# Attention PV product with values as stationary operand, two heads on two column halves, probabilities scaled before they are turned

### Which function is being tuned?

```python
# per branch: A (8 heads of 64, sliding window, sinks), B (8 of 64), M (4 of 128, memory), C (8 of 64, three dilated groups)
p = softmax(mask(q @ k.T * scale))            # A: the sink joins the denominator
o = p @ v                                     # (256, 512) per branch; C: the three groups share one denominator
y = einsum('bsnc,ncd->bsnd', o, w_branch[l])
x = x + einsum('bsnd,de->bse', sigmoid(gate_pre + b_gate) * y, w_out[l])
x = x + square(relu(rms_norm(x, g_mlp[l]) @ w_up[l])) @ w_down[l]
```

### Which lines change?

The values become the stationary operand and the turned probabilities stream, so a head's output arrives turned: rows of the bank are the head's 64 channels, columns the 128 queries. Two heads share one PV item; their matmuls alternate and write partitions 0 to 63 and 64 to 127 of the bank, from columns 0 to 63 and 64 to 127 of the array. M keeps one head of 128 columns per item. A reciprocal of the row sum and a scaling of the probabilities (`pnorm`, VectorE, once per head and block) are put between exp and the transposes. The division at the end becomes a plain copy; the 64 output transposes go, and the branch output is split in one ScalarE and one VectorE instruction of 128x1024. A's sink takes one more column of exp in place of its own small chain. B's heads now come in pairs; A's are paired otherwise, with the layout of its queries (the copy is four instructions in place of two).

```diff
@@ -378,7 +378,7 @@
         dests = {"A": ("qA", "kA"), "M": ("qM", "kM"), "B": ("qB%d" % (hs[0] // 4), "kB%d" % (hs[0] // 4))}.get(branch)
         for g in range(sts[0]["gs"]):
             ds = dests or ("qC%d" % g, "kC%d" % g)
-            cost = 4 * sts[0]["blocks"] * P / 2400 + (0.25 if branch in "AC" else 0.15)
+            cost = 4 * sts[0]["blocks"] * P / 2400 * (2 if branch == "B" else 1) + (0.25 if branch in "AC" else 0.15)
             sc = item("scores", "PE", cost, [o for d in ds for o, _ in plain_turns[d]], sts=sts, g=g,
                       turns=[t for d in ds for _, t in plain_turns[d]])
             sc.opens = len(sts)
...
@@ -392,46 +392,55 @@
                           last_part=masks_of[n_in][-1] if g else None)
                 sc.closed_by.append(mk)
                 masks_of[n_in].append(mk)
+        copies = []
         for st, own in zip(sts, masks_of):
-            i, h, gs, blocks = st["i"], st["h"], st["gs"], st["blocks"]
-            den_free = group_at[i - 2] if i >= 2 else None
-            ex = item("exp", "ACT", act_cost(gs * blocks * P, 1) + 0.2, [own[-1], den_free["onorm"] if den_free else None], st=st, i=i,
-                      tile=own[-1], den_free=den_free["opener"] if den_free else None)
-            st["turns"], copies = [], []
+            gs, blocks = st["gs"], st["blocks"]
+            ex = item("exp", "ACT", act_cost(gs * blocks * P, 1) + 0.2, [own[-1]], st=st, tile=own[-1])
+            nm = item("pnorm", "DVE", 0.2 + dve_cost(gs * blocks * P), [ex], st=st)
+            st["turns"] = []
             free_at = st["pt_before"]["pv"] if st["pt_before"] else None
             for b in range(0, gs * blocks, 4):
                 m = min(4, gs * blocks - b)
-                pt = item("pturn", "PE", 0.06 + 0.108 * m, [ex], st=st, c=b, m=m)
+                pt = item("pturn", "PE", 0.06 + 0.108 * m, [nm], st=st, c=b, m=m)
                 pt.opens = 1
                 pc = item("pcopy", "ACT", act_cost(m * P), [pt, free_at], chain="pcopy", of=pt, st=st, c=b, m=m, pv=free_at)
                 pt.closed_by = [pc]
                 st["turns"].append(pt)
                 copies.append(pc)
-            vs = {"A": ("vA",), "M": ("vM",), "B": ("vB%d" % (h // 4),)}.get(branch, ("vC0", "vC1", "vC2"))
-            pv = item("pv", "PE", 0.22 * gs * blocks, copies + [values_at[v] for v in vs], st=st, pcs=st["turns"], first=st["first"],
-                      k=count("pv"), values=[values_at[v] for v in vs], group=group_at[i])
+        first, i = sts[0], sts[0]["i"]
+        vs = {"A": ("vA",), "M": ("vM",), "B": ("vB%d" % (first["h"] // 4),)}.get(branch, ("vC0", "vC1", "vC2"))
+        pv = item("pv", "PE", 0.22 * first["gs"] * first["blocks"] + 0.2, copies + [values_at[v] for v in vs], sts=sts,
+                  first=first["first"], k=count("pv"), values=[values_at[v] for v in vs], group=group_at[i])
+        for st in sts:
             st["pv"] = pv
-            if st["first"]:
-                pv.opens = 1
-                group_at[i]["opener"] = pv
-            if st["ends"]:
-                extra = []
-                if branch == "A":
-                    k = count("sink")
-                    sd = item("sinkdiff", "DVE", 0.17, [ex], i=i, s0=group_at[i]["s0"], k=k, tile=own[-1])
-                    extra = [item("sinkexp", "ACT", 0.2, [sd], i=i, k=k)]
-                on = item("onorm", "DVE", dve_cost(BW) + 0.3 + (0.2 if branch == "A" else 0), [pv] + extra, i=i, branch=branch, tt=tt,
-                          heads=heads, pv=pv, group=group_at[i], sink=k if branch == "A" else None)
-                group_at[i]["onorm"] = on
-                group_at[i]["opener"].closed_by = [on]
-                outs_at[l, branch, tt] = on
-
+        if first["first"]:
+            pv.opens = 1
+            group_at[i]["opener"] = pv
+        if sts[-1]["ends"]:
+            on = item("oevict", "DVE", dve_cost(BW), [pv, split_at.get(branch)], branch=branch, tt=tt, pv=pv, group=group_at[i])
+            group_at[i]["opener"].closed_by = [on]
+            outs_at[l, branch, tt] = on
+
+    def split_outs(l, branch, dest, order):
+
+        name, c0 = STAT[dest]
+        came = [outs_at[l, branch, tt] for tt in range(TT)]
+        readers = [r for c in range(BW // P) for r in stat_last.get((name, c0 + c), (None, None, []))[2]]
+        k = count("osplit")
+        hi = item("osplit_hi", "ACT", act_cost(BW * TT), came + readers, order=order, branch=branch, c0=c0, name=name, k=k,
+                  groups=[on.a["group"]["opener"] for on in came], readers=max((r.a["n"] + 1 for r in readers), default=0))
+        lo = item("osplit_lo", "DVE", dve_cost(BW * TT), [hi], order=order, branch=branch, c0=c0, name=name, k=k)
+        split_at[branch] = lo
+        for c in range(BW // P):
+            stat_last[name, c0 + c] = (lo, lo, [])
+
+    split_at = {}
     group_at, outs_at, gates_at, mix_of = [], {}, [], {}
 
     def heads_of(l, branch, heads):
         if branch == "A":
-            together = [(h, h + A_H // A_KV) for h in range(A_H // A_KV)]
-        elif branch == "C":
+            together = [(h, A_H // A_KV + (h ^ 1)) for h in range(A_H // A_KV)]
+        elif branch in "BC":
             together = [(h, h + 1) for h in range(0, heads, 2)]
         else:
             together = [(h,) for h in range(heads)]
...
@@ -554,9 +563,7 @@
                 else:
                     if branch not in r_turned:
                         r_turned[branch] = True
-                        for c in range(0, BW // P, 2):
-                            turn(("o", branch), [outs_at[l, branch, tt] for tt in range(TT)], c, 2, P, "r%d" % (a % 2), "split", l=l,
-                                 order=axis[0] - 8.0, from_groups=[outs_at[l, branch, tt] for tt in range(TT)])
+                        split_outs(l, branch, "r%d" % (a % 2), axis[0] - 8.0)
                     j = pieces("w_branch", BW, cg * BW, BW, l, "r%d" % (a % 2), row0=b * BW)
                     mx = item("mix", "DVE", 1.25 if a == 0 else 2.5, [j.last, gated[cg]], i=gated[cg].a["i"], job=j, cg=cg, first=a == 0)
                     mix_of[gated[cg].a["i"]] = mx
...
@@ -798,6 +805,9 @@
 
         def gain_of(a, c, wd=P):
             return g_all[0:wd, a["l"], GCOL[a["gain"]] + c:GCOL[a["gain"]] + c + 1]
+
+        def den_of(st):
+            return den[:, st["top"]:st["top"] + 1]
 
         def top_of(st):
             return neg_top[:, st["top"]:st["top"] + 1]
...
@@ -970,10 +980,11 @@
                                                     ps_d[:, job.j % 2].rearrange("p t (h d) -> p t h d", d=2 * HD)[:, :, :, 0:HD],
                                                     ACT.Copy)
                     elif a["rope"] == "aq":
-                        for tt in range(TT):
-                            split = dict(v=A_KV)
-                            last = nc.scalar.activation(tile[:, tt].rearrange("p (j v d) -> p v j d", d=HD, **split),
-                                                        ps_d[:, job.j % 2, tt].rearrange("p (v j d) -> p v j d", d=HD, **split), ACT.Copy)
+                        to = tile.rearrange("p t (a b v d) -> p v b t a d", b=2, v=A_KV, d=HD)
+                        of = ps_d[:, job.j % 2].rearrange("p t (v a b d) -> p v b t a d", b=2, v=A_KV, d=HD)
+                        for v in range(A_KV):
+                            for b in range(2):
+                                last = nc.scalar.activation(to[:, v, b ^ v], of[:, v, b], ACT.Copy)
                     else:
                         w = job.cn if seg.get("st") else max(g["col"] + g["n"] * g["d"] for g in a["segs"])
                         last = nc.scalar.activation(tile[:, :, 0:w], ps_d[:, job.j % 2, :, 0:w], ACT.Copy)
...
@@ -1036,15 +1047,15 @@
                 elif it.kind == "exp":
                     st = a["st"]
                     act.wait_ge(masked, a["tile"].a["e"] + 1)
-                    if a["den_free"] is not None:
-                        emptied(act, a["den_free"])
-                    p = prob_of(st)[:, 0:st["gs"] * st["blocks"] * P]
-                    nc.scalar.activation(p, p, ACT.Exp, bias=top_of(st), scale=-1.0,
-                                         accum_out=den[:, a["i"] % 2, st["h"]:st["h"] + 1]).then_inc(prob_ready, 1)
-                elif it.kind == "sinkexp":
-                    d = den_sink[:, a["i"] % 2]
-                    act.wait_ge(sink_shifted, a["k"] + 1)
-                    nc.scalar.activation(d, d, ACT.Exp).then_inc(sink_ready, 1)
+                    p = prob_of(st)[:, 0:st["gs"] * st["blocks"] * P + (st["branch"] == "A")]
+                    nc.scalar.activation(p, p, ACT.Exp, bias=top_of(st), scale=-1.0, accum_out=den_of(st)).then_inc(prob_ready, 1)
+                elif it.kind == "osplit_hi":
+                    for opener in a["groups"]:
+                        emptied(act, opener)
+                    if a["readers"]:
+                        act.wait_ge(unit_done, a["readers"])
```

(97 more changed lines are left out.)

### Where does the old version spend its time?

How to read it: one execution, slowest core, us unless ns; L and a number is a source line. 1 busy time by engine, 2 the same in 40 slices (tenths; PEclk the granted TensorE clock), 3 DMA queues, 4 the chain that set the end, 5 groups by cost and what they waited for, 6 DMA issues and landing times.

```text
span 1238.0 us, 17641 instructions
## 1 busy us (share of the span) xinstructions
PE 1227.8 (99%) x6296; PEld 1018.7 (82%) x6296; DVE 783.5 (63%) x1223; ACT 701.3 (57%) x1087; POOL 157.4 (13%) x127
## 2 busy tenths in 40 slices
PE   8999999999999999999999999999999999999998
PEld 7888888877778888888888888888777888888887
DVE  5857768875556664444567576788655567554454
ACT  6667766654554465545566677666544454644543
POOL 5612334200000000000021223342000000000000
PEclk9999999999999999999999999999999999999999
DMA  9545444455437556565555454444543455555652
GB/s 250 199 135 154 144 136 146 152 167 147 130 112 228 173 178 184 192 180 189 191 162 183 138 156 136 137 136 154 170 134 122 132 196 182 171 191 183 187 186 102
DMA packets 111221, 202.62 MB, mean 164 GB/s; under 512 B 10016, under 2 KB 18720, under 8 KB 111136
## 3 DMA queue, kind: packets, MB, share of 16 engines
q1 hardware_dynamic: 106128, 194.64, 50.7%
q10 hardware_dynamic: 4464, 6.82, 1.7%
q0 software_dynamic: 544, 0.03, 0.1%
HBM read 200.41 MB, written 1.05 MB: 163 GB/s over the span
## 4 chain that ended last, share of the span: by engine, by line
PE 98%; DMA 1%; ACT 0%; issue 0%; ACTq 0%; DVE 0%
PE ps_d L1355 23%; PE ps_d L1357 22%; PE ps_d L1356 22%; PE ps_b L1355 5%; PE ps_b L1356 5%; PE ps_b L1357 5%; PE ps_b L1435 5%; PE ps_b L1389 5%; PE ps_b L1408 4%; PE ps_b L1414 2%; DMA xs<-in_x_dram 1%; PE ps_d L1330 0%; ACT k_c L998 0%; ACT L1042 0%; ACT w_hi L927 0%
## 5 line engine op out<-in xcount | busy, mean ns | idle before, releaser
L1092 DVE TENSOR_TENSOR w_lo<-raw,w_hi 128x1024 fp32r<-128x1024 f32 (+4 forms) x381 | 450.9, 1187 | 309.3 <-ACT w_hi L927 308.0
L927 ACT ACTIVATE w_hi<-raw 128x1024 fp32r<-128x1024 f32 (+4 forms) x381 | 392.1, 1029 | 448.2 <-PE ps_d L1357 349.9
L1355 PE MATMUL ps_d<-w_hi,h_hi 128*128 128x512 f32 (+3 forms) x704 | 285.8, 406 | 0.0
L1357 PE MATMUL ps_d<-w_hi,h_lo 128*128 128x512 f32 (+3 forms) x704 | 267.7, 380 | 0.0
L1356 PE MATMUL ps_d<-w_lo,h_hi 128*128 128x512 f32 (+3 forms) x704 | 266.8, 379 | 0.0
L1355 PE MATMUL ps_d<-w_hi,r_hi 128*128 128x512 f32 (+1 forms) x552 | 219.3, 397 | 0.0
L1357 PE MATMUL ps_d<-w_hi,r_lo 128*128 128x512 f32 (+1 forms) x552 | 214.1, 388 | 0.0
L1356 PE MATMUL ps_d<-w_lo,r_hi 128*128 128x512 f32 (+1 forms) x552 | 213.8, 387 | 0.0
L1355 PEld LDWEIGHTS ps_d<-w_hi,h_hi 128*128 128x128 f32 x704 | 132.6, 188 | 26.1 <-issue 4.6
L1357 PEld LDWEIGHTS ps_d<-w_hi,h_lo 128*128 128x128 f32 x704 | 132.3, 188 | 25.6
L1356 PEld LDWEIGHTS ps_d<-w_lo,h_hi 128*128 128x128 f32 x704 | 132.9, 189 | 18.9
(11 more groups left out here) (156 smaller groups left out, 1277.8 us busy)
## 6 DMA issues: line engine op xcount, KB each, us to landing
raw<-in_w_in_dram SPq DMA_DIRECT2D x151, 512.0 KB, 3.5
raw<-in_w_up_dram SPq DMA_DIRECT2D x64, 512.0 KB, 3.6
raw<-in_w_down_dram SPq DMA_DIRECT2D x64, 512.0 KB, 3.7
raw<-in_w_branch_dram SPq DMA_DIRECT2D x32, 512.0 KB, 3.7
raw<-in_m_w_kv_dram SPq DMA_DIRECT2D x16, 512.0 KB, 4.7
raw<-in_w_out_dram SPq DMA_DIRECT2D x16, 512.0 KB, 3.6
early<-in_b_gate_dram ACTq DMA_DIRECT2D x16, 256.0 KB, 3.6
raw<-in_w_in_dram SPq DMA_DIRECT2D x8, 384.0 KB, 3.5
```

Source lines behind the costliest of these rows:

```text
L927: nc.scalar.activation(w_hi[:, u % RING, 0:kn, 0:cn], raw[:, u % RAW, 0:kn, 0:cn], ACT.Copy).then_inc(hi_split, 1)
L1092: nc.vector.tensor_tensor(w_lo[:, u % RING, 0:kn, 0:cn], raw[:, u % RAW, 0:kn, 0:cn], w_hi[:, u % RING, 0:kn, 0:cn].bitcast(F32), ALU.subt ...
L1355: nc.tensor.matmul(o, hi[:, a["c"], cut], wh, start=a["first"], stop=False)
L1357: last = nc.tensor.matmul(o, lo[:, a["c"], cut], wh, start=False, stop=a["last"])
```

### How long did it take before?

| what | value |
|---|---|
| measured, median of 3 runs | 1242.31 us (1241.2 to 1244.36) |
| profiled execution, its span | 1239.82 us, 1238.0 us |
| TensorE busy | 1227.8 us, 99% of the span |
| VectorE, ScalarE busy | 783.5 us (63%), 701.3 us (57%) |
| share of the last-ending chain: PE in all, PV (L1435), transposes (L1389), scores (L1408), transposes of probabilities (L1414) | 98%, 5%, 5%, 4%, 2% |
| PV instructions that stream 64 columns (A, B, C), 128 columns (M) | 480, 64 |
| VectorE, one 128x512 output division; one 128x8 reciprocal | 692 ns; 202 ns |
| VectorE busy in the slice 800 to 900 us, the fullest | 77.96 us |

### Did it help?

Change in run time: -1.4%.

| | before | after |
|---|---|---|
| median of 4 runs | 1241.76 us | 1225.29 us (1222.76 to 1226.56) |
| profiled execution, its span | 1239.82 us, 1238.0 us | 1222.76 us, 1221.0 us |

The ratio is 0.9861, 95% interval 0.9839 to 0.9883: the kernel is 16.5 us faster. The prediction was 1219 us, range 1206 to 1236.

What follows compares the result with a forecast made beforehand. The prediction took TensorE, busy 99% of the span, to bound the kernel. Its terms, 7 (transposes) + 25 (PV) - 5 (layout switches) - 4 (waits) = 23 us off 1242, gave 1219 us, range 1206 to 1236.

Steps and rivals of the forecast that it cites:

- Bound by TensorE: Where the change acts, TensorE is busy 99% of the span, VectorE 63%; TensorE's own time and new waits count.
- PV falls by 25 us because halves overlap and 64-column loads are short: PV of A, B and C, 480 instructions: a pair takes about 107 to 115 ns in place of 218, some 25 us less.
- Layout changes cost 0.1 us for each of 48 bursts, 5 us in all: Paired PV bursts: 48 of them switch the array's layout and back, put at 0.1 us each, 5 us lost.
- Four us of new waits: TensorE: 112 scalings lengthen the chain from exp to transposes, delaying low parts of weights and C's last heads; 4 us allowed.
- 7 us for 64 output transposes: Output transposes on TensorE: all 64 are removed, at 109 ns each, so 7 us go.
- C's heads end late: Branch C's last heads are delayed by the scalings; if only they go wrong, the time ends near 1230 us.

### Why was the prediction right, and the term that was mis-sized?

The prediction had 1219 us; 1225.3 us was measured, inside its range, and 16.5 of the forecast 23 us came. The main cause of the gain is that two heads' PV products overlap on the two column halves of the array. With the two heads of a burst one after the other and both on the same half, all else kept (half of the outputs are then overwritten), the kernel took 1249.0 us: 23.7 us more than the changed kernel, and more than the 1241.5 us of the kernel before on the same chip. Without that overlap the change would have been a loss.

- *Bound by TensorE.* Right. TensorE is busy 99% of the span before and after. Taking out all 112 reciprocals and scalings made VectorE 49.5 us less busy and moved the time by 0.6 us, to 1224.7 us.
- *PV falls by 25 us because halves overlap and 64-column loads are short.* Right in size, and in the overlap. A further instruction of a burst costs 54 ns where it cost 109 before (a burst of 12 takes 0.81 us, one of 24 takes 1.46); 480 of them make 26 us. The loads shrank from 191 to 136 ns, but no run shows that this was needed: with both heads on one half an instruction took 109 ns, as before, and the stream of 128 columns alone takes 107 of them, as a score instruction of 256 columns takes 215. The Trainium skill, "TensorEngine Tiling (Array Packing)", section "Key Properties", says that different tiles can load weights and multiply in parallel; this trace agrees, with those 54 ns against 109.
- *Layout changes cost 0.1 us for each of 48 bursts, 5 us in all.* This is the step that was mis-sized. With 64 full-array products set between the blocks of the bursts the kernel took 1261.4 us, with the same products at the bursts' ends 1239.9 us: a round trip costs 0.34 us (0.28 to 0.37). In the changed kernel a burst pays 0.16 us on its way in (0.81 - 12 x 0.054), and what stands behind it 0.20 us for the way back (a large product 0.43 us in place of 0.23). By the shapes in its trace, 16 of the 96 sides of the bursts touch scores that use 64 rows of the array and pay a change of their own there in either kernel. So the bursts add 48 ways in and 32 ways back, by estimate 48 x 0.16 + 32 x 0.20 = 14 us, 9 more than allowed. The timeline of the changed kernel shows it at one burst of 12 among large products: 0.65 us were to be saved and 0.34 came, so 0.31 us went at its edges. The Trainium skill's "TensorEngine Tiling (Array Packing)", section "Key Properties", says that a change of tiling mode, as against a change of tile, drains the engine; this trace agrees in that a change of layout costs 0.16 to 0.20 us while alternating between the two halves costs nothing that shows.
- *Four us of new waits.* Too high. The waits named in the profile rose by 2.1 us. Of these 1.7 stand where transposes stood before (next item), and the 0.6 us that the kernel without reciprocals and scalings saved leaves little for VectorE's added work.
- *7 us for 64 output transposes.* Too large by almost 2 us. In each layer eight of them stood ahead of scores that wait for a copy by ScalarE; without them the wait grew from 0.53 to 1.40 us, by just the 0.87 us that they took. The other 48 at 109 ns make 5.2 us. With 48 of the 64 left out of the kernel before, 3.5 us went (2.0 to 5.1); 12 of those stood ahead of that wait, and the other 36 make 3.9 us.
- *C's heads end late.* Did not happen: the last burst of C in the first layer starts at 368.06 us where the last head's burst started at 372.10.

The 0.1 us for a layout change rested on no row, though the trace of the kernel before had one. Its chain of waits around eight score instructions on 64 rows each, four on either half of the rows:

```profile
...
307.03 1.06 PE ps_b L1408 x8
308.09 0.43 PE ps_d L1355
...
```

Overlapped, eight at 215 ns should take 0.86 us, and they took 1.06; the large product behind took 0.43 us in place of 0.23. Each way cost 0.20 us there already.

With the measured terms the sum is 26 - 14 + 5.2 - 0.4 (the waits beyond those 1.7 us) = 17 us, against 16.5 measured. That the result ended so near the forecast is in part luck: the allowance of 4 us for waits, hardly used, took up part of the 9 us that were missing for the layout changes.

### What carries over to other kernels?

Two narrow products side by side on column halves halve the price of a further fp32 instruction (109 to 54 ns here), but each visit to that layout costs about a third of a microsecond. So make bursts long: at 54.5 ns saved for each instruction, a burst of 6 only pays for its visit, and by that estimate a burst of 4 here loses while one of 24 gives a microsecond. Set such a burst beside other work that leaves the full array, and one way back serves both. Before counting what an instruction's removal saves, see what waits behind it: 16 of the 64 transposes stood ahead of a wait and saved nothing. When a kernel is bound by one engine, an operation moved to an engine with a third of its span free can be taken as free, once a run without it says so.

### What was not expected of the hardware?

With the two heads in program order, one wholly after the other and on different halves, bursts of 8, 12 and 24 took 0.59, 1.07 and 2.38 us; with both on the same half 1.02, 1.45 and 2.76 us; with the heads alternating 0.59, 0.81 and 1.46 us. TensorE does not hold to the program's order here. The starts of the single matmuls of the burst of 12 with the heads in turn, in us from its first, fall into two rows: 0, 0.16, 0.27, 0.38, 0.49, 0.60 and 0.28, 0.44, 0.55, 0.65, 0.76, 0.87. The second head began while three of the first head's six were still to start, and in the burst of 24 while three of its twelve were. So a head of four instructions is overlapped whole, and a longer one only at its end. The whole kernel took 1233.7 us in that order, so a third of the way to no overlap at all (8.4 of 23.7 us), not all of it. Alternating the heads in the program is still worth those 8.4 us.
